# Attention: one fused VectorE instruction per branch for the bias addition and the maximum

### What does this kernel compute?

```python
N_HEADS, HEAD_DIM, SEQ, Q_BLOCK = 16, 64, 256, 128

def masked_softmax(logits, mask):
    l = jnp.where(mask, logits.astype(jnp.float32), -1e30)
    m = jnp.max(l, axis=-1, keepdims=True)
    e = jnp.where(mask, jnp.exp(l - m), 0.0)
    return e / jnp.maximum(jnp.sum(e, axis=-1, keepdims=True), 1e-30)
...
        s_s = jnp.einsum('bqgrd,bqgnkd->bqgrnk', qb, ks) + bias_s
...
        p_s = masked_softmax(s_s, mask_s)
        o_s = jnp.einsum('bqgrk,bqgkd->bqgrd', p_s.astype(dt), vs.reshape(B, Q_BLOCK, G, n_sel_tok, Dh))
...
        s_w = jnp.einsum('bqgrd,bkgd->bqgrk', qb, kw) + bias_w
        p_w = masked_softmax(s_w, mask_w[:, None, None, :])
        o_w = jnp.einsum('bqgrk,bkgd->bqgrd', p_w.astype(dt), vw)
```

### What does the change do?

Instead of one addition over both branches and one reduction over both, each branch has one `tensor_tensor_reduce`: it writes (scores + bias) * -1 and the minimum of that, starting from 3e38, into `nmx`. The minimum of the negated sums is the negated maximum. ScalarE's exponential takes its input with scale -1. One semaphore, `nmx_done`, goes away; `S_done` now stands for both results.

```diff
@@ -853,12 +852,12 @@
             for n in range(TB * H):
                 b, h = divmod(n, H)
                 w = P * (b + 1)
-                act.wait_ge(nmx_done, n + 1)
+                act.wait_ge(S_done, n + 1)
                 if n >= 2:
                     act.wait_ge(PT_ps, n - 1)
                 for br in range(2):
                     last = nc.scalar.activation(Psb[:, n % 2, br, 0:w], Ssb[:, n % 2, br, 0:w], ACT.Exp,
-                                                bias=nmx[:, n % 2, br:br + 1], accum_out=rs[:, b, br, h:h + 1])
+                                                scale=-1.0, bias=nmx[:, n % 2, br:br + 1], accum_out=rs[:, b, br, h:h + 1])
                 last.then_inc(P_done, 1)
                 if n:
                     probs_T(n - 1)
@@ -1319,13 +1318,11 @@
                 dve.wait_ge(S_ps, n + 1)
                 if n >= 2:
                     dve.wait_ge(P_done, n - 1)
-                bias = tt[:, h, S - w:S].unsqueeze(1).broadcast_to([P, 2, w])
-                v.tensor_tensor(Ssb[:, n % 2, :, 0:w],
-                                ps[:, n % 2, :].rearrange("p (r s) -> p r s", r=2)[:, :, 0:w],
-                                bias, ALU.add).then_inc(S_done, 1)
-                dve.wait_ge(S_done, n + 1)
-                v.tensor_reduce(nmx[:, n % 2, :], Ssb[:, n % 2, :, 0:w], AX.X, ALU.max, negate=True)\
-                    .then_inc(nmx_done, 1)
+                for br in range(2):
+                    last = v.tensor_tensor_reduce(Ssb[:, n % 2, br, 0:w], ps[:, n % 2, S * br:S * br + w],
+                                                  tt[:, h, S - w:S], -1.0, 3e38, ALU.add, ALU.min,
+                                                  nmx[:, n % 2, br:br + 1])
+                last.then_inc(S_done, 1)
                 if n == 1:
                     compressed_out(1)
                 if n == H:
```

More of the change, by code:

```diff
@@ L323, in trunk @@
         S_done = sem("S_done")
-        nmx_done = sem("nmx_done")
         P_done = sem("P_done")
```

### Where does the old version spend its time?

The page is one execution under the profiler, slowest core; times in us unless marked ns, Lnnn a source line. Parts: engine busy times, 40 slices in busy tenths (PEclk is TensorE's granted clock), DMA queues, the critical chain, the costliest instruction groups (busy, mean ns, idle before and its releaser), DMA issues.

```text
span 1609.2 us, 21619 instructions
## 1 busy us (share of the span) xinstructions
PE 1541.8 (96%) x8115; PEld 1306.7 (81%) x8115; DVE 1250.6 (78%) x1031; ACT 1039.8 (65%) x989; POOL 25.2 (2%) x36
## 2 busy tenths in 40 slices
PE   7899999999777899999999999999999999999997
PEld 7889999889667678888888888888888888888886
DVE  6864444667458578898898898888889889888886
ACT  5744343466356457787777777777777777777774
POOL 1000000010000000000000000000000000000000
PEclk9999999989779989999999999999999999999999
DMA  9559855465201459999999999999999999999970
GB/s 303 192 131 234 282 185 188 152 200 189 79 1 53 151 204 368 369 347 362 370 345 362 370 352 353 371 349 348 383 346 351 381 350 348 379 352 351 374 292 26
DMA packets 209374, 448.22 MB, mean 279 GB/s; under 512 B 9308, under 2 KB 53692, under 8 KB 209325
## 3 DMA queue, kind: packets, MB, share of 16 engines
q1 hardware_dynamic: 204780, 431.41, 75.9%
q0 software_dynamic: 4112, 15.34, 4.1%
q10 hardware_dynamic: 432, 0.79, 0.2%
HBM read 442.26 MB, written 5.24 MB: 278 GB/s over the span
## 4 chain that ended last, share of the span: by engine, by line
PE 84%; DVE 7%; DMA 3%; ACT 3%; issue 1%; SPq 1%; DVEq 0%; ACTq 0%
PE ps L1535 23%; PE ps L1537 22%; PE ps L1536 22%; PE ps L1564 3%; PE ps L1566 3%; PE ps L1565 3%; DMA raw<-in_ffn_w_gu_dram 2%; DVE wlo L968 2%; PE ps L2011 2%; DMA raw<-in_rg_w_in_dram 1%; ACT whi L569 1%; DVE Ssb L1323 1%; DVE nmx L1327 1%; PE ps L1553 1%; PE ps L1913 1%
## 5 line engine op out<-in xcount | busy, mean ns | idle before, releaser
L968 DVE TENSOR_TENSOR wlo<-raw,whi 128x2048 fp32r<-128x2048 f32 (+1 forms) x408 | 929.7, 2282 | 250.9 <-ACT whi L569 248.6
L569 ACT ACTIVATE whi<-raw 128x2048 fp32r<-128x2048 f32 (+1 forms) x408 | 778.2, 1909 | 366.0 <-PE ps L1537 263.6
L1535 PE MATMUL ps<-whi,xeh 128*128 128x512 f32 x896 | 359.6, 401 | 1.6 <-DVE xel L1407 1.6
L1537 PE MATMUL ps<-whi,xel 128*128 128x512 f32 x896 | 354.8, 396 | 0.0
L1536 PE MATMUL ps<-wlo,xeh 128*128 128x512 f32 x896 | 354.4, 396 | 0.0
L1537 PEld LDWEIGHTS ps<-whi,xel 128*128 128x128 f32 x896 | 169.0, 189 | 40.2
L1535 PEld LDWEIGHTS ps<-whi,xeh 128*128 128x128 f32 x896 | 169.0, 189 | 39.1 <-issue 1.8
L1536 PEld LDWEIGHTS ps<-wlo,xeh 128*128 128x128 f32 x896 | 169.1, 189 | 37.6
L1535 PE MATMUL ps<-whi,hth 128*128 128x512 f32 x448 | 178.8, 399 | 0.0
L1564 PE MATMUL ps<-xTh,whi 128*128 128x256 f32 x608 | 174.7, 287 | 4.1 <-ACT xrp L658 1.9
L1537 PE MATMUL ps<-whi,htl 128*128 128x512 f32 x448 | 177.4, 396 | 0.0
(11 more groups left out here) (307 smaller groups left out, 1505.9 us busy)
## 6 DMA issues: line engine op xcount, KB each, us to landing
raw<-in_moe_w_gu_dram SPq DMA_DIRECT2D x224, 1024.0 KB, 5.3
raw<-in_moe_w_down_dram SPq DMA_DIRECT2D x112, 1024.0 KB, 5.2
raw<-in_ffn_w_gu_dram SPq DMA_DIRECT2D x24, 1024.0 KB, 5.9
raw<-in_ffn_w_down_dram SPq DMA_DIRECT2D x12, 1024.0 KB, 5.0
raw<-in_rg_w_in_dram SPq DMA_DIRECT2D x8, 1024.0 KB, 13.2
raw<-in_ple_w_gate_dram SPq DMA_DIRECT2D x8, 1024.0 KB, 4.9
raw<-in_rg_w_out_dram SPq DMA_DIRECT2D x4, 1024.0 KB, 13.2
raw<-in_nsa_w_q_dram SPq DMA_DIRECT2D x4, 1024.0 KB, 5.5
```

The costliest lines, as they stand in the source:

```text
L569: nc.scalar.activation(whi[:, n % SPL, 0:width], raw[:, n % RAW, 0:width], ACT.Copy)\
L968: v.tensor_tensor(wlo[:, n % SPL, 0:width], raw[:, n % RAW, 0:width], whi[:, n % SPL, 0:width].bitcast(F32), ALU.subtract).then_inc(lo_don ...
L1535: mm(to, sh, mh_, start=start, stop=False)
L1537: return mm(to, sl, mh_, start=False, stop=stop)
```

### What were the times without the change?

| what | value |
|---|---|
| median of 3 runs | 1612.12 us (1607.48 to 1612.37) |
| profiled execution, its own time | 1611.26 us |
| its span | 1609.2 us |
| granted TensorE clock, mean | 0.976 |
| busy over the span | TensorE 96%, VectorE 78%, ScalarE 65% |
| the chain that ended last | TensorE 84%, VectorE 7%, ScalarE 3% |
| 443 to 470 us, busy | TensorE 22.05, VectorE 13.78, ScalarE 16.09 of 27 us |
| 477 to 512 us, busy | TensorE 28.06, VectorE 30.15, ScalarE 26.45 of 35 us |
| L978, half a weight split in these steps | 4 of 1.215 us; there one bias addition starts 2.45 us after another |

### What was predicted before the run?

Attention was taken as bound by a shared loop of waits in batch 0, and by lone waits, VectorE or TensorE in batch 1. Terms of 2.0, 0.5, 1.6, 2.2 and 1.6 sum to 7.9 us; less 2 gives 1606 us, range 1601 to 1612.

### What happened to the run time?

The edit hardly moved the run time (-0.38%).

| what | before | after |
|---|---|---|
| median | 1610.56 us (5 runs) | 1603.43 us (5 runs, 1602.83 to 1606.73) |
| ratio | | 0.9962, 95% interval 0.9945 to 0.9978 |
| span of the profiled execution | 1609.2 us | 1601.0 us |
| from the first step of the attention loop to the first combination behind it | 71.34 us | 64.23 us |

The kernel became faster by 0.38%, 6 us by the ratio and 7.1 us by the medians. The forecast of 1606 us started from the median of the first three runs, 1612.12 us; five runs have 1610.56 us. The time from the loop's start on VectorE to the combination behind it (`qT` from PSUM, 514.45 us before, 505.55 us after) fell by 7.11 us. What stands behind it took 1094.75 us before and 1095.45 us after; the loop started 1.79 us earlier (443.11 and 441.32 us), in code that the change does not touch.

What follows compares the result with a forecast made beforehand.

Steps and rivals of the forecast that it cites:

- a fused instruction takes 0.29 us at 128 elements, 0.42 us at 256: Attention loop, VectorE: fused instruction assumed to run at the addition's rate, 0.16 us fixed plus 1.03 ns an element.
- seven pairs of steps in batch 0 share a loop of waits: Batch 0, 14 heads: each two-head loop of 2.79 us shortens by 0.28 us, 2.0 us in all.
- steps 0 and 1, waited for alone: Batch 0, heads 0 and 1, each waited for alone: 0.5 us gained.
- steps 16, 17 and 31, waited for alone: Batch 1, heads 16, 17 and 31: the pair of instructions falls from 1.42 to 0.87 us, giving 1.6 us.
- four steps with a combination, VectorE the limit: Batch 1, four heads with a combination on VectorE, started 2.78 us apart: 0.55 us each, 2.2 us.
- four steps with half a weight split, TensorE near: Batch 1, four heads 2.45 us apart, TensorE's own work about 1.9 us a head: 0.4 us each, 1.6 us.
- the other steps of batch 1 give nothing: Batch 1, the remaining heads: bound by TensorE, so no gain.
- taken off for readout and a start for each branch: 2 us subtracted, since reading out each minimum and a start per branch may cost more than the addition's 0.16 us.
- the gain reaches the end: Behind attention: the mixture of experts is filled by TensorE to 97% and more, weight buffers full, so attention's gain carries through.

### Why was the prediction right, and which of its steps failed?

The main cause is that VectorE makes one pass over the scores where it made two. In batch 0 the time from the start of the addition to the start of the exponential fell from 0.91 us (461.84 to 462.75) to 0.55 us (456.33 to 456.88). Two steps share one loop of waits (VectorE, exponential, transposes, next scores), and that loop fell from 2.79 to 2.43 us, by the same 0.36 us. With addition and maximum kept apart but issued by branch, with the same semaphore to ScalarE as in the fused form, the kernel took 1610.78 us against 1610.89 us; so it is the pass saved and not the form of the program. Fused in batch 0 alone it took 1605.72 us, in batch 1 alone 1606.78 us. Not much more is to be had in batch 0 this way: in steps 5 to 16 TensorE is now busy for 13.30 of 13.48 us.

The forecast was 1606 us, 6.1 below the 1612.12 us it started from; the median was 1603.43 us, 7.1 below before. That the two come so close is in part luck: two terms were too large by 2.9 us together, 1.75 us came from two places that the prediction held at nothing, and 2 us were taken off for a cost that did not show. Step by step, in the loop's own time:

| step of the prediction | forecast | measured |
|---|---|---|
| a fused instruction takes 0.29 us at 128 elements, 0.42 us at 256 | 0.29, 0.42 | 0.288, 0.422 |
| seven pairs of steps in batch 0 share a loop of waits | 2.0 us | 2.57 us (estimate) |
| steps 0 and 1, waited for alone | 0.5 us | 0.03 us |
| steps 16, 17 and 31, waited for alone | 1.6 us | 1.90 us |
| four steps with a combination, VectorE the limit | 2.2 us | 0.69 us |
| four steps with half a weight split, TensorE near | 1.6 us | 0.17 us |
| the other steps of batch 1 give nothing | 0 | 0.87 us |
| TensorE's clock in steps 2 to 5 | not foreseen | 0.88 us (estimate) |
| sum | 7.9 us | 7.11 us |
| taken off for readout and a start for each branch | 2 us | nothing |

**The price of the instruction was right, and the allowance on top of it was wrong.** The readout of 83 ns exists, but the next pass starts 0.216 us after the one before it at 128 elements, and 0.349 us at 256 (means), readout included, which is 0.07 us less than the listed duration. The slope is (0.349 - 0.216) / 128, about 1.04 ns an element, against 1.03 for the addition before. The fixed part from start to start is thus about 0.08 us against 0.16 us in the duration. The Trainium skill, page "Perfetto Trace Analysis", section "Optimizing Scalar/DVE Operations", says that an instruction has a fixed overhead for its data access, which the profiled latency shows about twice, because the write acknowledgement overlaps the next instruction; the trace agrees, with 0.16 us in the duration against 0.08 from start to start. Its figure of about 125 ns on PSUM is above the 0.08 us measured here, and the measurement decides.

**The term for the four steps with half a weight split failed.** The prediction took VectorE as the limit before and TensorE, at about 1.9 us a step, as the next one. But ScalarE had two exponentials, a copy and half a split there, 2.41 us a step, and was busy for 9.83 us of 9.83 before the change and 9.66 of 9.66 after. Relieving VectorE could give no more than the 0.04 us a step between the two. With the splits of both engines taken out of the loop the changed kernel did these four steps in 7.01 us instead of 9.66, with TensorE busy throughout, so the next limit behind ScalarE is TensorE with 1.75 us. ScalarE's own work in these steps was not added up: its split comes two steps earlier in the program, and delays the exponential that these steps wait for.

**The four steps with a combination, counted at 0.55 us each, gave 0.69 us together and not 2.2.** Two of the four gave 0.63 us each, more than forecast. Between steps 19 and 20 the change lost 0.54 us (2.77 to 3.31) and from 18 to 19 it lost 0.04: TensorE ran there at its lower level, 1.2 GHz, with four transposes in 1.12 us against 0.66 us at the higher one, and VectorE sat idle for 1.2 us waiting for scores. The low clock was there before too (granted 0.77 over these steps, 0.71 after), behind the idle time around step 17, where TensorE waits 3.7 us for the exponential (4.4 us before); but there VectorE was slower still, without a wait in the 2.77 us from step 19 to 20, and hid it.

**The clock gave something that was not foreseen.** In every trace of this case in which batch 0 is fused, TensorE kept the full clock in steps 2 to 5 (granted 1.00, 3.52 us each time); in each with separate passes there it was granted 0.68 or 0.69, and took 5.30 to 5.37 us. Three later steps at full clock took 4.49 us before (460.14 to 464.63 us, two long spacings and a short one). With them in place of steps 2 to 5, steps 2 to 16 would have taken 19.57 us (4.49 + 15.08), seven pairs of about 2.79, where they took 20.45; so 0.88 us of the gain is the clock's, an estimate. In the kernel before, TensorE came back to 2.4 GHz around 449.2 us, waited 0.39 us for the exponential before 452.72 us, and then worked at 1.2 GHz until about 456 us:

```profile
451.02 0.44 PE L1913 MATMUL ps<-sq,Psb 128*128 128x128 f32 x2 [1.38 <-DVE xn L1287]
...
452.72 0.69 PE L1913 MATMUL ps<-sq,Psb 128*128 128x128 f32 x2 [0.39 <-ACT Psb L860]
```

The wait alone does not decide it: the same 0.39 us stand once in each later pair of steps of that kernel (460.89 and 463.68 us, for two), and the clock stayed at 1.00. What tips it is not shown. The Trainium skill, page "TensorE: Matmul & The Clock Gate", Part 1, says that a hardware block sets the clock by how busy the matrix engine has been lately; the traces agree as far as the fall is missing in the three where that wait is gone.

**The smaller terms offset one another.** Steps 0 and 1, counted at 0.5 us, gave nothing in this pair of traces, as the long stretch from step 0 to 2 is set by the matrix products of `compressed_out` and the multiplication behind them, mostly at a low clock. The stretch varies from trace to trace, with the moment at which the clock comes back: 7.39, 7.59 and 7.74 us where batch 0 is fused, 7.75, 7.77 and 8.08 us where it is not, so some 0.3 us may be the change's. The steps of batch 1 that the prediction called bound by TensorE were not wholly so before: 22 to 24 fell from 3.75 to 3.12 us and 28 to 31 from 5.50 to 5.26 us.

**That the gain reaches the end was right.** Behind the loop the kernel took 1094.75 us before and 1095.45 us after; in the four other kernels of this case it was 1095.08 to 1095.26 us.

### What carries over to other kernels?

Fusing two passes of VectorE over the same tile pays even where VectorE is idle much of the time, if the tile lies in a loop of waits that few buffers share: price it as the shortening of that loop divided by the steps in flight, not by busy shares. Before counting on relief in a step with extra work, add up every other engine's work in the steps that feed it, since the second limit may stand a hair's breadth behind the first. And work moved out of a loop that has become bound by another engine must find idle time elsewhere, or it is paid for in full, here 4.3 us for 2.65.

### What did the runs show of the hardware?

- Independent VectorE instructions of 128 or 256 elements start 0.22 and 0.35 us apart while being listed with 0.29 and 0.42 us. That spacing holds the readout of an accumulator, listed with 83 ns.
- An instruction that adds, negates and keeps a minimum ran at about the rate of a plain addition, 1.04 against 1.03 ns an element, both with the scores in PSUM and the bias in SBUF.
- Behind a stretch at the low clock, a wait of 0.38 or 0.39 us less in front of TensorE's transposes went with full clock over three steps: 3.52 us at granted 1.00 against 5.30 to 5.37 us at 0.68 or 0.69, in three traces each way. The same wait later in the loop left the clock at 1.00.
